# Prompt-chunk value rows shared between VectorE and TensorE, and a seven-slot row ring in phase two

## The chip, the core and the metric

The kernel runs on one NeuronCore of a Trainium2 chip. The metric is the device time of one execution in microseconds (us). Five engines run their own instruction streams and meet at semaphores: TensorE (PE, matrix products into eight PSUM banks), VectorE (DVE), ScalarE (ACT), GpSimd (POOL, which here only issues indirect DMAs) and SyncE (SP, which issues the plain DMAs). All DMAs share the core's 16 DMA engines.

## The reference

One step of a hybrid layer, with the same weights for a prompt of 128 tokens and a latent sequence of 512 tokens. What matters here is cut to:

```python
h = rmsnorm(x) * (1 + sc_a) + sh_a
q, k, v, xr, xg, ga, gr = split(h @ w_in)           # 1024, 256, 256, 1024 x 4 columns
a_out = attention(q, k, v) @ w_attn_o               # latent: windowed, rotary, cached keys
r_out = (rg_lru(conv(xr)) * gelu(xg)) @ w_rnn_o     # two directions
x = x + g_a * ((sigmoid(ga) * a_out + sigmoid(gr) * r_out) @ w_out)
h = rmsnorm(x) * (1 + sc_f) + sh_f
# PEER, in chunks of 128 tokens: 8 heads x top 16 = 128 experts per token
act = gelu(sum_d u_tab[eidx][.., d] * h[d])         # 128 dot products per token
y = sum_k (g * act)[k] * v_tab[eidx[k]]             # 128 weighted rows per token
x = x + g_f * y;  out = rmsnorm(x)
```

u_tab and v_tab have 16384 rows of 1024 float32 values. So each chunk needs 128 gathers of u ("a u row": one indirect DMA that brings 4 KB to each of 128 partitions, 0.524 MB) and 128 gathers of v ("a v row", the same size). There are five chunks: chunk 0 is the prompt, chunks 1 to 4 are the latent tokens.

## The kernel before

The program is written out engine by engine (SP, PE, ACT, DVE, POOL), and the order of each is the order of the text. It has three parts.

**Phase one** (prompt, to 416 us of the profile) and **phase two** (latent tokens, 417 to 1256 us) run the same dense stages. In phase two they are: the LRU stage (417 to 621 us: for each j of 8, the products xr and xg, a convolution, the gates, two scans), the first merge (gr and ro products, then the eight q products, 621 to 791 us), attention (791 to 918 us), the second merge (ga and ao, 918 to 1031 us), the output product with the second norm (1031 to 1109 us), and the head stage (pq products and top-k of chunk 1, from 1109 us).

Weights come in tiles of 1 MB (two products of 128 columns each) into WR = 4 buffers w_tile, taken in turn by the list `tiles`. SP loads them in the order of that list; `load_tile` (L470 and L472) first waits until the last product that read the buffer's earlier tile is full. What else SP issues stands in the same queue: ahead of the tile xr 4 of phase two it waits for the routing of chunk 0, loads the LRU weights (`load_lru`, L492), stores part of the adaLN result (L520) and reads it back (L522). The gates of the LRU stage (L651) wait for those LRU weights.

The 128 u rows and 128 v rows of chunk 0 are worked off during phase two, between other work of VectorE. GpSimd fetches them into RING0 = 5 slots `ring0`: three in h2_all and two in ring0_more. `serve(n)` on VectorE takes the next n rows: a u row is a dot product of 128x1024 (L1186), a v row a multiply-add of 128x1024 into one of two accumulators, gf_row and final_row (L1191, L1195). The u rows end with the first merge; the v rows follow: six for each of the eight attention units, 16 ahead of the second merge, six behind each of its eight outputs, two behind each of the first eight column blocks of the output product.

In phase two the value projection v is computed in the LRU stage at j = 6 and 7 (L665), on TensorE just ahead of the gates of j - 1.

**The tail** gathers the rows of chunks 1 to 4. It has five steps, [u1], [u2, v1], [u3, v2], [u4, v3], [v4], in the list `steps`; `turns` spells out the order of the rows, alternating within a step. `by` says who works a row: u rows VectorE (L1209), v rows TensorE, as two products of a diagonal matrix of the weights with the row (L843; ScalarE writes the diagonal in `diags`), of chunk 4 every second v row VectorE (L1217). GpSimd fetches in the order of `turns` into RING = 18 slots: four in attn, two in ring0_more, eight in the weight buffers and four in featT. The first EARLY = 36 turns use only six slots, since the weight buffers are still in use, and are fetched during the head stage. Each step but the last two also routes the next chunk on VectorE (`route`, twelve pieces, the rows of the step spread between them).

Of the kernel before, what the change touches and what calls it, by code (L numbers as in the profile page):

```python
# [11 lines left out]
P = 128  # L12
# [24 lines left out]
def hybrid_step(nc, ins, outs, ada_scratch):  # L37
# [67 lines left out]
    for ph in PHASES:  # L105
# [24 lines left out]
        for m in range(AHEAD):  # L130
            unit((ph, "gr", m), m % AHEAD)
        output_units("gr", "ro")
# [57 lines left out]
    for ph in PHASES:  # L190
        def output_tiles(a, o):
            for m in range(0, AHEAD, 2):
                tile((ph, a, m), (ph, a, m + 1))
            for m in range(0, KD, 2):
# [9 lines left out]
        if ph:  # L204
            tile((ph, "k"), (ph, "k", NKV - 1))
            tile((ph, "v"), (ph, "v", NT[1] // 2 - 1))
# [14 lines left out]
    slot = {key: i % WR for i, key in enumerate(tiles)}  # L221
    fill = {key: i // WR + 1 for i, key in enumerate(tiles)}
# [25 lines left out]
    SOFT_AT = 96  # L248
# [4 lines left out]
    EARLY_ROWS = 2  # L253


    turns = [(*step[n % len(step)], n // len(step)) for step in steps for n in range(len(step) * SLOTS)]
# [16 lines left out]
    RING0 = 5  # L273
    assert NT[0] == 1

    with ExitStack() as ctx:
# [95 lines left out]
        ring0 = [h2_all[:, c, :] for c in range(C1 + 1, NCH)] + [ring0_more[:, i, :] for i in range(2)]  # L372
        assert len(ring0) == RING0
# [75 lines left out]
        def _(sp_):  # L449
# [61 lines left out]
            for ph in PHASES:  # L511
                lo = tiles.index((0, "xr", 0)) + 1 if ph == 0 else tiles.index((1, "xr", 0))
                hi = tiles.index((1, "xr", 0)) if ph == 0 else len(tiles)
                for key in tiles[lo:hi]:
# [12 lines left out]
                    if key == (ph, "out", 0):  # L527
# [6 lines left out]
                        sp_.dma_start(ffn_row, ins["norm_ffn_g"][0].partition_broadcast(P)).then_inc(rows_in, 16)  # L534
                    load_tile(key)
# [20 lines left out]
        def _(pe):  # L556
# [61 lines left out]
            for ph in PHASES:  # L618
# [34 lines left out]
                for j in range(LB):  # L653
# [3 lines left out]
                    if ph and j >= LB - NKV:  # L657
# [3 lines left out]
                        wv_ = arrived((ph, "v"))  # L661
                        u = open_unit((ph, "v", i))
                        for t in range(2):
                            for k in range(KD):
                                last = nc.tensor.matmul(u[:, t * KVW:(t + 1) * KVW],  # L665
                                                        hT[:, k, (2 * i + t) * P:(2 * i + t + 1) * P], wv_[:, k, :],
                                                        start=(k == 0), stop=(k == KD - 1))
                        close_unit((ph, "v", i), last)
# [16 lines left out]
                for m in range(AHEAD):  # L685
                    merge_gate("gr", m)
                others_left()
# [146 lines left out]
            for turn, (table, c, k) in enumerate(turns):  # L834
# [3 lines left out]
                if k == 0 and c - C1 >= 2:  # L838
# [844 lines left out]
```

## Time and profile before

| | us |
|---|---|
| three runs | 2762.9, 2771.8, 2772.73 |
| median | 2771.8 |
| the profiled execution | 2771.76 |
| its span in the trace | 2769.7 |

| engine | busy us | share of the span |
|---|---|---|
| TensorE products | 1941.6 | 70% |
| VectorE | 1726.2 | 62% |
| GpSimd | 1458.9 | 53% |
| ScalarE | 464.7 | 17% |

The span is the time from the first to the last instruction of the trace; about 2 us of the execution lie around it. The kernel moves 803.72 MB, 671.17 MB of it by GpSimd's row gathers. No engine is busy throughout, and what bounds the kernel changes with the stage, so the table of stages is the view to start from. In it each engine has its busy time and the number of its instructions in a stretch, and behind them stand the TensorE clock that was granted (1.00 is full speed), the mean busy share of the DMA engines, and the rate in GB/s. "Idle before" and "<-" name the time that an engine waited and what ended the wait.

### The profile page before, as it was taken

The numbers are of one execution on the slowest core, as the hardware profiler recorded it, in microseconds if no ns is written. First come the engines' busy times: TensorE is split into PE (matmuls) and PEld (weight loads), VectorE is DVE, ScalarE is ACT, GpSimd is POOL, SyncE is SP. The second block draws the span as 40 slices with busy tenths as digits, with TensorE's granted clock in tenths as the row PEclk, the third lists the DMA queues.
The fourth block names the chain that finished last, engine by engine and source line by source line (L and its number), as shares of the span: only waits on it lengthen the run. The fifth ranks groups of instructions, "written<-read, shape, count | busy, mean of one in ns | idle before, by whom it ended". The sixth has DMA issues, their size and how long they took to land.

```text
span 2769.7 us, 19693 instructions
## 1 busy us (share of the span) xinstructions
PE 1941.6 (70%) x5863; PEld 961.5 (35%) x5863; DVE 1726.2 (62%) x3577; ACT 464.7 (17%) x1065; POOL 1458.9 (53%) x1284
## 2 busy tenths in 40 slices
PE   6788649999686978980007666666666776776766
PEld 2578534444255437440002222222222222222222
DVE  1331586976789678599997656565556644444544
ACT  0441203550023000110001111111111111111111
POOL 0000002326625552236777777777777777777774
PEclk9899779999898989995559999989998998899897
DMA  9567436569956895446988999989999999999996
GB/s 287 186 225 240 145 122 213 189 199 343 340 178 217 308 364 176 149 155 240 328 269 323 364 343 366 353 333 351 362 364 368 362 377 369 357 367 371 371 386 249
DMA packets 310372, 803.72 MB, mean 290 GB/s; under 512 B 23230, under 2 KB 142830, under 8 KB 310260
## 3 DMA queue, kind: packets, MB, share of 16 engines
q0 software_dynamic: 184320, 671.17, 66.4%
q1 hardware_dynamic: 125948, 131.31, 14.6%
q8 instruction: 48, 0.79, 0.1%
q14 instruction: 56, 0.46, 0.0%
HBM read 799.44 MB, written 2.94 MB: 290 GB/s over the span
## 4 chain that ended last, share of the span: by engine, by line
DVE 24%; PE 23%; POOL 17%; DMA 15%; issue 14%; ACT 3%; DVEq 1%; another core or an unknown queue 1%; SPq 0%; PEldq 0%; ACTq 0%; PEld 0%; POOLq 0%
PE bank L843 11%; POOL big L1611 10%; PE bank L625 8%; DMA big<-in_peer_v_dram,eidx 7%; POOL attn L1611 3%; DVE big L1209 3%; POOL ring_more L1611 3%; ACT work L866 2%; DMA ring_more<-in_peer_u_dram,eidx 2%; PE bank L609 2%; DVE attn L1209 2%; DMA ring_more<-in_peer_v_dram,eidx 2%; DMA attn<-in_peer_v_dram,eidx 2%; DMA h_all<-in_peer_u_dram,eidx 1%; PE bank L799 1%
## 5 line engine op out<-in xcount | busy, mean ns | idle before, releaser
L843 PE MATMUL bank<-big,work 128*128 128x512 f32 x1196 | 607.7, 643 | 477.4 <-ACT work L866 238.6
L625 PE MATMUL bank<-big 128*128 128x128 f32 (+1 forms) x2336 | 677.9, 452 | 67.9 <-DVEq L1095 34.9
L1209 DVE CUSTOM_DVE_ANT_0 big<-big,h_all 128x1024 f32<-128x1024 f32 x319 | 383.1, 1225 | 283.1 <-DMA big<-in_peer_u_dram,eidx 250.5
L843 PEld LDWEIGHTS bank<-big,work 128*128 128x128 f32 x1196 | 222.7, 201 | 858.5 <-issue 777.7
L625 PEld LDWEIGHTS bank<-big 128*128 128x128 f32 x2336 | 374.7, 202 | 358.2 <-issue 336.9
L1611 POOL DMA_INDIRECT big<-in_peer_v_dram,eidx x341 | 388.8, 1140 | 130.5 <-issue 85.6
L1611 POOL DMA_INDIRECT big<-in_peer_u_dram,eidx x319 | 351.0, 1100 | 115.4 <-issue 94.8
L1611 POOL DMA_INDIRECT h_all<-in_peer_u_dram,eidx x78 | 93.2, 1195 | 555.6 <-DVEq L1557 420.2
L866 ACT ACTIVATE work<-ident,gw 128x128 f32<-128x128 f32 x448 | 175.9, 402 | 1071.6 <-PE bank L843 589.4
L843 PE MATMUL bank<-attn,work 128*128 128x512 f32 x400 | 209.2, 654 | 87.9 <-issue 43.3
L1611 POOL DMA_INDIRECT attn<-in_peer_u_dram,eidx x129 | 152.0, 1178 | 161.0 <-DVEq L1295 77.1
L1209 DVE CUSTOM_DVE_ANT_0 attn<-attn,h_all 128x1024 f32<-128x1024 f32 x129 | 155.4, 1225 | 105.9 <-DMA attn<-in_peer_u_dram,eidx 92.0
L1611 POOL DMA_INDIRECT ring_more<-in_peer_u_dram,eidx x114 | 135.7, 1191 | 106.9 <-DVE dots L1186 53.7
L1611 POOL DMA_INDIRECT ring_more<-in_peer_v_dram,eidx x108 | 119.6, 1107 | 92.8 <-DVE gf_row L1195 38.6
L1611 POOL DMA_INDIRECT attn<-in_peer_v_dram,eidx x115 | 129.4, 1126 | 47.5 <-issue 27.1
L843 PEld LDWEIGHTS bank<-attn,work 128*128 128x128 f32 x400 | 75.4, 203 | 217.8 <-issue 190.4
L843 PE MATMUL bank<-ring_more,work 128*128 128x512 f32 x196 | 103.9, 656 | 41.4 <-DMA ring_more<-in_peer_v_dram,eidx 22.7
L1611 POOL DMA_INDIRECT h_all<-in_peer_v_dram,eidx x76 | 89.0, 1171 | 74.2 <-DVE gf_row L1195 39.9
L866 ACT ACTIVATE work<-bank 128x128 f32<-128x128 f32 (+2 forms) x120 | 52.1, 434 | 438.7 <-PE bank L625 168.5
L1209 DVE CUSTOM_DVE_ANT_0 ring_more<-ring_more,h_all 128x1024 f32<-128x1024 f32 x64 | 77.7, 1224 | 56.2 <-DMA ring_more<-in_peer_u_dram,eidx 50.5
L1186 DVE CUSTOM_DVE_ANT_0 h_all<-h_all 128x1024 f32<-128x1024 f32 x78 | 95.0, 1224 | 24.7 <-DMA h_all<-in_peer_u_dram,eidx 21.5
L1217 DVE SCALAR_TENSOR_TENSOR mix_region<-big,gw,mix_region 128x1024 f32<-128x1024 f32 x42 | 53.9, 1287 | 60.6 <-DMA big<-in_peer_v_dram,eidx 53.9
(210 smaller groups left out, 1983.8 us busy)
## 6 DMA issues: line engine op xcount, KB each, us to landing
big<-in_w_in_dram SPq DMA_DIRECT2D x44, 1024.0 KB, 7.3
big<-in_w_ada_dram SPq DMA_DIRECT2D x24, 1024.0 KB, 5.5
big<-in_peer_w_q_dram SPq DMA_DIRECT2D x16, 1024.0 KB, 5.7
big<-in_w_rnn_o_dram SPq DMA_DIRECT2D x8, 1024.0 KB
big<-in_w_attn_o_dram SPq DMA_DIRECT2D x8, 1024.0 KB, 7.3
big<-in_w_out_dram SPq DMA_DIRECT2D x8, 1024.0 KB, 14.7
big<-in_peer_v_dram,eidx POOLq DMA_INDIRECT x341
big<-in_peer_u_dram,eidx POOLq DMA_INDIRECT x319
```

The costliest lines, as they stand in the source:

```text
L609: last = nc.tensor.matmul(u[0:2, 0:TC], cond[:, k, :], w[:, k, :], start=(k == 0), stop=(k == KD - 1))
L625: last = nc.tensor.matmul(u[:, 0:n], w[:, k, col:col + P], src[:, k, 0:n], start=(k == 0), stop=(k == KD - 1))
L799: last = nc.tensor.matmul(u[:, 0:TC], mixT[:, k, t * P:(t + 1) * P], w[:, k, :], start=(k == 0), stop=(k == KD - 1))
L843: last = nc.tensor.matmul(psum[2 * (c % 2) + i][:, :], diag[:, (n - 1) % DIAGS, :], ring[r][:, i * 512:(i + 1) * 512], start=(k == 0), sto ...
L866: return nc.scalar.activation(out, in_, func, **kw)
L1186: V.tensor_tensor_reduce(ring0[r], ring0[r], h2_all[:, 0, :], 1.0, 0.0, ALU.mult, ALU.add, dots[:, s_:s_ + 1]).then_inc(slot0_used, 1)
L1209: V.tensor_tensor_reduce(ring[r], ring[r], h2_all[:, c, :], 1.0, 0.0, ALU.mult, ALU.add, dots[:, k:k + 1]).then_inc(row_used["vector"], 1)
L1217: V.scalar_tensor_tensor(a_, ring[r], gw[:, c, k:k + 1], a_, ALU.mult, ALU.add)\
L1611: g.indirect_dma_start(dst, None, ins["peer_" + table][0], bass.IndirectOffsetOnAxis(ap=eidx[:, c, k:k + 1], axis=0)).then_inc(landed, 16)
```

## The change

1. **v rows of chunk 0.** `FRONT_V = SLOTS // 2`: only the first 64 v rows of chunk 0 are served in phase two. The other 64 become turns of the tail's first step, spread between the u rows of chunk 1 behind the first 36 turns, and are worked by TensorE like the other v rows. The first step has 192 turns in place of 128. VectorE adds the sum of its own 64 rows as before (`add_sums(0, acc0)`) and that of TensorE's at the end of the first step (`add_peer(0)`, new). The serve counts in the text are not changed, so the 64 rows are used up with the attention units and the 16 behind them.
2. **Seven slots.** RING0 goes from 5 to 7. The two new slots lie in the fourth weight buffer, so in phase two the tiles use only three buffers (WR1 = 3) until the last output tile, `out` 3, which takes the fourth and waits until all rows in front of the tail are worked off.
3. **The value projection of phase two** moves from j = 6 and 7 of the LRU stage behind the first four gr products, and its tile in the list with it.
4. ScalarE's `diags` goes by turns in place of one chunk's slots, and its exponential for the next chunk stands 22 turns behind the routing piece that feeds it.

The diff, cut to its core:

```diff
             if ph and j >= LB - NKV:
                 unit((ph, "k", j - LB + NKV), 2 * ((j + 1) % 2))
-                unit((ph, "v", j - LB + NKV), 2 * ((j + 1) % 2) + 1)
...
+        if ph:
+            for i in range(NT[1] // 2):
+                unit((ph, "v", i), 4 + i)
         output_units("gr", "ro")
...
-    slot = {key: i % WR for i, key in enumerate(tiles)}
-    fill = {key: i // WR + 1 for i, key in enumerate(tiles)}
+    WR1 = 3
+    slot, fill, fills_of, in_slot, tile_before = {}, {}, [0] * WR, [None] * WR, {}
+    front_at, out_at = tiles.index((1, "xr", 0)), tiles.index((1, "out", D // TC - 1))
+    for i, key in enumerate(tiles):
+        b = i % WR if i < front_at else (i - front_at) % WR1 if i < out_at else WR1 if i == out_at else (i - out_at - 1) % WR
+        fills_of[b] += 1
+        slot[key], fill[key], tile_before[key] = b, fills_of[b], in_slot[b]
+        in_slot[b] = key
...
+    FRONT_V = SLOTS // 2
...
+    late_v = SLOTS - FRONT_V
+    first_turns = [("u", C1, k) for k in range(EARLY)]
+    for i in range(SLOTS - EARLY):
+        first_turns.append(("u", C1, EARLY + i))
+        n0, n1 = (j * late_v // (SLOTS - EARLY) for j in (i, i + 1))
+        first_turns += [("v", 0, FRONT_V + k) for k in range(n0, n1)]
...
-    RING0 = 5
+    RING0 = 7
+    FRONT_ROWS = SLOTS + FRONT_V
...
+        ring0 += [big[:, WR1 * TILE + i * D:WR1 * TILE + (i + 1) * D] for i in range(2)]
...
             def load_tile(key):
-                i = tiles.index(key)
-                if i >= WR:
-
-                    u = last_unit[tiles[i - WR]]
+                if tile_before[key] is not None:
+                    u = last_unit[tile_before[key]]
                     sp_.wait_ge(bank_full[bank[u]], use[u])
...
+                    if key == tiles[out_at]:
+                        sp_.wait_ge(slot0_used, RING0 + FRONT_ROWS)
                     load_tile(key)
...
-                    if s_ is None or s_ == 2 * SLOTS or (s_ == SLOTS and not gelu0[0]):
+                    if s_ is None or s_ == SLOTS + FRONT_V or (s_ == SLOTS and not gelu0[0]):
                         return
...
                 merge("ga", "ao", KD)
+                serve(2 * SLOTS)
...
                 if step is steps[0]:
                     dve.wait_ge(final_in, 48)
+                    add_peer(0)
                     final(0, hot[:, 0:D])
```

**SyncE at the start of phase two.** `big<-in_w_in_dram` are weight tiles, here xr 0, xg 0, xr 2, xg 2; `mix_region<-in_lru` the LRU weights; a bank in brackets is the product that the load waits for. Before:

```order
L472 DMA big<-in_w_in_dram 128x8x256 [waits bank_full5] x2
L472 DMA big<-in_w_in_dram 128x8x256 [waits bank_full2]
L472 DMA big<-in_w_in_dram 128x8x256 [waits bank_full5]
L492 DMA mix_region<-in_lru_w_a_dram 128x8x128 [waits route_ready]
L492 DMA mix_region<-in_lru_w_a_dram 128x8x128
L492 DMA mix_region<-in_lru_w_i_dram 128x8x128 x2
```

and now:

```order
L499 DMA big<-in_w_in_dram 128x8x256 [waits bank_full5]
L499 DMA big<-in_w_in_dram 128x8x256 [waits bank_full2]
L499 DMA big<-in_w_in_dram 128x8x256 [waits bank_full5]
L499 DMA big<-in_w_in_dram 128x8x256 [waits bank_full2]
L519 DMA mix_region<-in_lru_w_a_dram 128x8x128 [waits route_ready]
L519 DMA mix_region<-in_lru_w_a_dram 128x8x128
L519 DMA mix_region<-in_lru_w_i_dram 128x8x128 x2
```

The fourth tile, xg 2, stands in the same place, but it waited for a product of phase one (bank 5) and now goes into the buffer of xr 0: it waits for bank 2, the product xr of j = 1 in phase two, and the LRU weights stand behind it.

**VectorE at the end of the 16 rows ahead of the second merge.** L1195 and L1230 are v rows of chunk 0; the pair L1429, L1430 (now L1464, L1465) merges one of the eight outputs. Before:

```order
L1195 SCALAR_TENSOR_TENSOR final_row<-h_all,gw,final_row 128x1024
L1429 SCALAR_TENSOR_TENSOR work<-work,bank 128x512
L1430 TENSOR_TENSOR mix_region<-mix_region,work 128x512
L1195 SCALAR_TENSOR_TENSOR gf_row<-h_all,gw,gf_row 128x1024
L1195 SCALAR_TENSOR_TENSOR final_row<-ring_more,gw,final_row 128x1024
L1195 SCALAR_TENSOR_TENSOR gf_row<-ring_more,gw,gf_row 128x1024
L1195 SCALAR_TENSOR_TENSOR final_row<-h_all,gw,final_row 128x1024
L1195 SCALAR_TENSOR_TENSOR gf_row<-h_all,gw,gf_row 128x1024
L1195 SCALAR_TENSOR_TENSOR final_row<-h_all,gw,final_row 128x1024
L1429 SCALAR_TENSOR_TENSOR work<-work,bank 128x512
L1430 TENSOR_TENSOR mix_region<-mix_region,work 128x512
```

and now:

```order
L1230 SCALAR_TENSOR_TENSOR final_row<-h_all,gw,final_row 128x1024
L1464 SCALAR_TENSOR_TENSOR work<-work,bank 128x512
L1465 TENSOR_TENSOR mix_region<-mix_region,work 128x512
L1464 SCALAR_TENSOR_TENSOR work<-work,bank 128x512
L1465 TENSOR_TENSOR mix_region<-mix_region,work 128x512
```

The six rows behind each merge are gone, and so are the 16 in the output stage.

**GpSimd at the 37th turn of the tail.** `eidx` are the expert numbers; in brackets who must have worked off the slot's earlier row. Before:

```order
L1611 DMA big<-in_peer_u_dram,eidx 128x1024 [waits tiles_left]
L1611 DMA big<-in_peer_u_dram,eidx 128x1024 x11
L1611 DMA attn<-in_peer_u_dram,eidx 128x1024 [waits vector_row_used,head_ready]
L1611 DMA attn<-in_peer_u_dram,eidx 128x1024 [waits vector_row_used] x3
L1611 DMA ring_more<-in_peer_u_dram,eidx 128x1024 [waits vector_row_used] x2
L1611 DMA big<-in_peer_u_dram,eidx 128x1024 [waits vector_row_used] x10
```

and now, some twenty fetches further on:

```order
L1649 DMA big<-in_peer_u_dram,eidx 128x1024 [waits vector_row_used]
L1649 DMA big<-in_peer_v_dram,eidx 128x1024 [waits vector_row_used]
L1649 DMA big<-in_peer_u_dram,eidx 128x1024 [waits tensor_row_used,head_ready]
L1649 DMA attn<-in_peer_v_dram,eidx 128x1024 [waits vector_row_used]
L1649 DMA attn<-in_peer_u_dram,eidx 128x1024 [waits tensor_row_used]
```

Where only u rows stood, about two v rows stand among three u rows, and the slots pass between VectorE and TensorE.

## Rows read from the trace of the kernel before

**Rows 1.** Stages: busy (x count) of PE, PEld, DVE, ACT, POOL; clock, DMA, GB/s.

```profile
417.00:621.00 204.00, 196.59 (x477) 92.52 (x478) 158.96 (x236) 94.01 (x132) 60.11 (x53) 0.97 0.64 204
621.00:757.00 136.00, 115.69 (x260) 50.23 (x258) 94.13 (x155) 5.70 (x9) 88.84 (x73) 0.94 0.94 335
...
918.00:1031.00 113.00, 96.37 (x224) 42.48 (x224) 83.80 (x74) 6.59 (x10) 63.67 (x58) 0.95 0.97 354
1031.00:1109.00 78.00, 65.45 (x288) 56.50 (x288) 63.72 (x98) 4.33 (x12) 23.69 (x18) 0.89 0.56 183
...
1271.00:1457.00 186.00, 0.41 (x1) 0.44 (x2) 176.69 (x430) 3.37 (x9) 145.64 (x110) 0.50 0.89 304
...
1480.00:1821.00 341.00, 234.89 (x467) 82.12 (x465) 202.05 (x452) 47.13 (x116) 266.47 (x235) 0.96 0.96 359
...
2201.00:2567.00 366.00, 257.89 (x513) 97.57 (x514) 164.83 (x273) 52.78 (x133) 270.03 (x257) 0.92 0.97 369
```

**Rows 2.** Timeline of SyncE, start of phase two: start, us, what.

```profile
419.64 0.99 SPq L492 DMA_DIRECT2D mix_region<-in_lru_w_a_dram  x2
420.68 3.11 SPq L492 DMA_DIRECT2D mix_region<-in_lru_w_i_dram  x2
423.83 5.76 SPq L520 DMA_DIRECT2D ada_scratch<-h_all  x1
...
440.59 0.38 SPq L472 DMA_DIRECT2D big<-in_w_in_dram  x1
```

**Rows 3.** DMA issues, whole program: KB each, median us to landing.

```profile
mix_region<-in_lru_w_i_dram SPq DMA_DIRECT2D x4, 512.0 KB, 10.7
```

**Rows 4.** The same view, 580 to 720 us.

```profile
big<-in_w_in_dram SPq DMA_DIRECT2D x7, 1024.0 KB, 12.7
```

**Rows 5.** Timeline of TensorE in the LRU stage.

```profile
447.26 3.60 PE L651 MATMUL bank<-work,mix_region 128*128 128x512 f32 x8
...
557.61 23.22 PE L625 MATMUL bank<-big 128*128 128x512 f32 x48 [7.14 <-DVEq L1095]
580.66 7.07 PE L665 MATMUL bank<-big 128*128 128x256 f32 x32
```

**Rows 6.** Timeline of VectorE; in brackets the idle time before.

```profile
594.04 0.69 DVE L1397 SCALAR_TENSOR_TENSOR work<-work 128x512 f32<-128x512 f32 x1 [7.80 <-ACT work L866]
...
634.79 0.68 DVE L1427 SCALAR_TENSOR_TENSOR mix_region<-work,bank 128x512 f32<-128x512 f32 x1
```

**Rows 7.** Waits of VectorE, 621 to 757 us: us, times, longest.

```profile
DVE h_all L1186 <- DMA h_all<-in_peer_u_dram,eidx: 21.5, 24, 3.2
DVE ring_more L1186 <- DMA ring_more<-in_peer_u_dram,eidx: 17.5, 15, 3.5
```

**Rows 8.** Timeline of TensorE, second merge to second norm.

```profile
918.15 96.37 PE L625 MATMUL bank<-big 128*128 128x512 f32 x224 [0.26 <-issue]
1031.11 30.72 PE L799 MATMUL bank<-big,mix_region 128*128 128x256 f32 x128 [16.59 <-DVEq L1432]
...
1083.36 1.97 PE L791 MATMUL bank<-ident,h_all 128*128 128x128 f32 x8 [6.84 <-DVE h_all L1525]
```

**Rows 9.** Groups of VectorE, 918 to 1109 us: count, busy, mean ns, idle.

```profile
L1195 DVE SCALAR_TENSOR_TENSOR gf_row<-h_all,gw,gf_row 128x1024 f32<-128x1024 f32 x24 | 31.0, 1290 | 13.8 <-DMA h_all<-in_peer_v_dram,eidx 7.2 <-ACTq L861 5.1 <-DVE mix_region L1430 1.3
...
L1430 DVE TENSOR_TENSOR mix_region<-mix_region,work 128x512 f32<-128x512 f32 x8 | 5.5, 692 | 0.3
```

**Rows 10.** Timeline of GpSimd in the tail's first step and behind it.

```profile
1282.95 0.94 POOL L1611 DMA_INDIRECT big<-in_peer_u_dram,eidx  x1 [0.30 <-issue]
...
1287.77 1.99 POOL L1611 DMA_INDIRECT big<-in_peer_u_dram,eidx  x1 [0.30 <-issue]
...
1466.25 1.68 POOL L1611 DMA_INDIRECT big<-in_peer_u_dram,eidx  x1 [7.10 <-DVE dots L1209]
```

**Rows 11.** As rows 1, shorter stretches.

```profile
960.00:980.00 20.00, 20.00 (x48) 8.79 (x47) 13.99 (x12) 0.60 (x1) 9.03 (x10) 1.00 1.04 400
...
2650.00:2700.00 50.00, 30.98 (x60) 11.31 (x60) 23.62 (x19) 4.84 (x12) 37.93 (x37) 0.89 1.01 385
```

More of the change, by code:

```diff
@@ L253, in hybrid_step @@
     EARLY_ROWS = 2
-    turns = [(*step[n % len(step)], n // len(step)) for step in steps for n in range(len(step) * SLOTS)]
+    late_v = SLOTS - FRONT_V
[4 more added lines that the diff above has]
+        first_turns += [("v", 0, FRONT_V + k) for k in range(n0, n1)]
+    step_turns = [first_turns] + [[(*step[n % len(step)], n // len(step)) for n in range(len(step) * SLOTS)]
+                                  for step in steps[1:]]
+    turns = [turn for part in step_turns for turn in part]
+    diffs_at, begin = {}, 0
+    for step, part in zip(steps, step_turns):
+        done = EARLY_ROWS * (2 * PH - 2) if begin == 0 else 0
+        if step[0][0] == "u" and step[0][1] + 1 < NCH:
+            diffs_at[step[0][1] + 1] = begin + done + (len(part) - done) * PH // PIECES
+        begin += len(part)
+    u_end = {c: n for n, (table, c, k) in enumerate(turns) if table == "u" and k == SLOTS - 1}
     taken = {"vector": 0, "tensor": 0}
@@ L272, in hybrid_step @@
     last_by_tensor = {c: k for (table, c, k), b in zip(turns, by) if b == "tensor"}
-    RING0 = 5
+    first_by_tensor = {c: SLOTS - len([1 for (_, c_, _), b in zip(turns, by) if b == "tensor" and c_ == c])
+                       if c == 0 else 0 for c in last_by_tensor}
+    RING0 = 7
+    FRONT_ROWS = SLOTS + FRONT_V
     assert NT[0] == 1
@@ L1052, in _, with diags @@
                     soft(0)
-            def diags(c, k0, k1):
-                for turn, (table, c_, k) in enumerate(turns):
-                    if by[turn] != "tensor" or c_ != c or not k0 <= k < k1:
+            def diags(t0, t1):
+                for turn in range(t0, t1):
+                    table, c, k = turns[turn]
+                    if by[turn] != "tensor":
                         continue
@@ L1064, in _ @@
             soft(C1)
-            for step in steps:
+            first = 0
+            for step, part in zip(steps, step_turns):
                 v_chunk = [c for table, c in step if table == "v"]
@@ L1069, in _ @@
                     act.wait_ge(gw_ready, c - C1 + 1)
-                    diags(c, 0, SOFT_AT)
+                end = first + len(part)
                 if u_chunk and u_chunk[0] + 1 < NCH:
+                    middle = diffs_at[u_chunk[0] + 1] + SOFT_LAG
+                    diags(first, middle)
                     soft(u_chunk[0] + 1)
-                for c in v_chunk:
-                    diags(c, SOFT_AT, SLOTS)
+                    diags(middle, end)
+                else:
+                    diags(first, end)
+                first = end
                 for c in u_chunk:
@@ L1577, in _ @@
             first = 0
-            for step in steps:
-                n_turns = len(step) * SLOTS
+            for step, part in zip(steps, step_turns):
                 if step is steps[-1]:
@@ L1582, in _ @@
                         link(V.memset(a_, 0.0))
-                left = n_turns - (next_turn[0] - first)
+                start = next_turn[0]
+                left = first + len(part) - start
                 if step[0][0] == "u" and step[0][1] + 1 < NCH:
```

52 lines of the change are left out of this document (27 added, 25 removed).

## The prediction

> **What bounds the kernel now.** I begin with the table of stages, since no engine is busy throughout, and look in each stage for the resource that has no pause [rows 1]. In the tail from 1480 us on it is the row traffic: 235 rows are issued from 1480 to 1821 us at a DMA share of 0.96 and 359 GB/s, 257 from 2201 to 2567 us at 0.97 and 369 GB/s, while VectorE and TensorE have gaps. That is 341 / 235 = 1.451 us and 1.424 us a row; a row is 0.524 MB. The tail's first step, 1271 to 1457 us, is another case: VectorE works 176.7 of 186 us, TensorE nothing, 110 rows are issued (92 of its own and 18 ahead), and DMA stands at 0.89 and 304 GB/s. So it is bound by VectorE, yet DMA has little left. Of phase two I read three places. In the first merge (621 to 757 us) VectorE waits 39.0 us for u rows [rows 7] with DMA at 0.94. In the second merge (918 to 1031 us) TensorE runs 96.37 us without a pause and then waits 16.59 us for VectorE [rows 8]. In the second norm it waits 6.84 us more for VectorE [rows 8].
>
> The sum is made against the profiled execution, 2771.76 us with a span of 2769.7 us; the median of the runs is 2771.8 us, so a difference in the span is one in the median.
>
> **What leaves phase two.** 64 v rows of 1.29 us [rows 9] are 82 us of VectorE, but only what TensorE waits for is on the path.
>
> - Second merge: 48 rows go. VectorE keeps the 16 ahead of it and eight merges of about 1.4 us. TensorE's 96.37 us stay and become the bound; behind its last product one merge remains, some 2 us. The wait of 16.59 us falls to about 2: **-14.5** (between -16.6 and -10).
> - Output stage: 16 rows go, and the wait of 6.84 us with them: **-6.8** (between -6.8 and -2). The last norm has no cover, before or after.
>
> **Start of phase two.** Weight tiles turn over three buffers, so xg 2 can't be loaded ahead: it waits for the product xr of j = 1. The time of that product is seen in the issue at 440.59 us, which waited for the same one [rows 2]. Behind xg 2 in SyncE's queue stand the LRU weights, which so far went out at 419.64 us. Now: 440.59 + 0.38 for xg 2, the last two of the four LRU loads issued from 442.0 us on (they begin 1.04 us behind the first, and their two issues take 3.11 us), landing 10.7 us later [rows 3], so 453 to 456 us. The gates that need them started at 447.26 us [rows 5]. VectorE and ScalarE have nothing else to do for j = 0, and the chain of the LRU stage starts there: **+6** (between +3 and +10). Behind this wait in the queue stand the store and read-back of the adaLN part, 11.7 us [rows 2], and xr 4, which is needed only two j later.
>
> **Value projection.** It has two units, each of 32 products; the second took 7.07 us [rows 5], and the first does the same work. The first, a j earlier, costs nothing now, since TensorE has a pause of 7.14 us behind it [rows 5]. The second is followed by the gates with no pause, and VectorE waited 7.80 us for what hangs on them [rows 6]: **-7**. The two units, 14.1 us, now stand ahead of the first ro product. TensorE reaches it at about 635 us, so that the first merge on VectorE goes from 634.79 us [rows 6] to about 642 us.
>
> **First merge.** That delay is one of an engine that is not the bound there: VectorE needs 72 rows in the stretch, and these come at the rate of DMA (0.94 busy, 335 GB/s with the weight tiles [rows 1]). Ring slots fill meanwhile: seven in place of five are two rows, 3 us, ahead. The best end: all 39 us of row waits vanish, then TensorE decides, with 136 - 115.7 = 20.3 us of idle time [rows 1] less the 14.1 us of both units, and some 6 us of products at the low clock behind pauses: -12. The worst: the delay of 7 us passes through, and a tile is late. Three buffers give gr 6 a lead of two products, 13.8 us (eight products of 96.37 / 14 = 6.88 us each take turns [rows 8]), and a tile took 12.7 us to land here [rows 4]: +8. I take **-2**, nearest to the DMA share. In the second merge the same lead exists, but the row traffic is gone by then.
>
> Phase two in sum: -14.5 - 6.8 + 6 - 7 - 2 = **-24** (between -41 and about 0).
>
> **What enters the tail.** 64 more rows in the first step, 33.6 MB. 174 rows are then to be issued where 110 were. At the rate of the next step, which has the same mixture of u and v rows and the same routing, 1.451 us [rows 1], they take 252.5 us, +66.5. At the stretch's own rate, 186 / 110 = 1.69 us, 294 us, +108. One thing separates these: GpSimd's issue lasts 145.64 / 110 = 1.32 us there against 266.47 / 235 = 1.13 us in the next step; single ones take 0.94 or 1.99 us [rows 10]. VectorE was busy 0.95 there and 0.59 in the next. With its 177 to 200 us of work over some 265 us it will be at about 0.73, four tenths of the way; of 1.69 us some 0.08 is waiting for slots, so I take 1.451 + 0.4 x (1.61 - 1.451) = 1.51 us: 263 us, **+77**. Against it stands the pause at the end of the step, where GpSimd waited 7.10 us for a slot [rows 10]: it then runs behind VectorE, not ahead, and the pause goes: **-7**. Together **+70** (between +59 and +101).
>
> The rest costs nothing: TensorE's 64 rows at about 2 to 4 us fit into a step in which it does nothing; ScalarE's 64 diagonals too; `add_peer(0)`, some 3 us of VectorE at the end of the step, lies under the rows that GpSimd issues ahead. The new wait on ScalarE for the routing's exponential holds back diagonals only, four of which are ahead. Later steps have the same rows as before.
>
> **Two rules of the Trainium skill against this.** The rows show 400 GB/s from 960 to 980 us and 385 GB/s from 2650 to 2700 us [rows 11]. The Trainium skill, DMA: Bandwidth & Descriptors, Where 436 GB/s comes from, puts the limit of one core's HBM reads at about 358 GB/s; by that the 174 rows would take 255 us, an estimate, and the term would be +62 in place of +70. The measured 385 decides, but the direction agrees: nothing is left for 64 rows at no cost.
>
> GpSimd's issue is longest where VectorE is busiest [rows 1]. The Trainium skill, GPSIMD Engine Reference, Key points, says that GpSimd shares its SBUF interfaces with VectorE and contends with VectorE instructions that have two SBUF inputs, which the dot products are. The averages agree; the single issues do not settle it, as 0.94 and 1.99 us stand close together [rows 10]. It is the first rival.
>
> **Sum.** 2769.7 - 24 + 70 = 2816 us of span, **2817 us** for the execution.
>
> **Rivals.**
>
> - *VectorE holds GpSimd back.* While VectorE works, rows can't be issued faster than in the first step now: 1.61 to 1.69 us. For: that step had almost no slot waits and still no better rate. Against: u rows that come late leave VectorE pauses. Tail +94 to +101: about 2845 us.
> - *Three buffers starve TensorE.* Tiles land later than a lead of 13.8 us in both merges, some 5 us at three or four places: about 2832 us.
> - *Not slower: VectorE's first step covers the new rows.* Place: 1271 to 1457 us. VectorE needs its 200 us anyway, and if rows come at GpSimd's shortest pace, 0.94 + 0.30 = 1.24 us [rows 10], 174 of them take 216 us: +30 - 7, with -24 about 2771 us. At the 1.31 us of 400 GB/s it is 2783 us. It decides from about 1.3 us a row. Against: no stretch of the tail has it.
> - *Faster: phase two gives back all 82 us.* It would take a second merge paced by VectorE throughout; TensorE's unbroken 96.37 us say no. 82 us less the 21 counted above are 61 us more: 2817 - 61 = about 2756 us.
> - *It doesn't do what it says:* seven slots bring nothing since the rate of DMA, not their number, holds the rows. That is inside my -2.
>
> **Chances.** My forecast 0.68, GpSimd held back 0.10, starved TensorE 0.10, covered 0.08, faster 0.04. The range goes over the bounds of the terms: low 2771.8 + 59 - 41 = 2790, high with the first rival 2771.8 + 101 - 24 = 2849. Half a per cent is 13.9 us, about what a measurement of this kernel can tell from no change. Slower by more: 0.68 + 0.10 + 0.10 = 0.88; within: 0.08; faster: 0.04.
>
> **What would show it.** In the changed profile: the first gates of phase two at about 453 us; no wait at the value projection, and VectorE's wait at j = 6 about 1 us; TensorE's wait behind the second merge about 2 us in place of 16.59; the tail starting some 24 us earlier; its first step 240 to 260 us long in place of 186, VectorE waiting for DMA in it, 174 rows issued at 1.5 us. I am wrong if the first step stays near 200 us, or if phase two shortens by more than 41 us.

## The result, and the profile after

| | before | after |
|---|---|---|
| median of 10 runs, us | 2770.08 | 2806.59 |
| lowest and highest | 2761.42, 2781.3 | 2796.35, 2815.58 |
| the profiled execution | 2771.76 | 2791.82 |
| its span | 2769.7 | 2789.9 |

The ratio after to before is 1.0131, with a 95% interval of 1.0109 to 1.0153: some 36 us slower. The forecast was 46 us slower. The profiled execution of after is faster than all its ten timed runs, so its 20 us of difference are read stage by stage below, and beside those of kernels that share a stage with it.

TensorE's timeline first. The columns are those of [rows 5] and [rows 8], and the lines answer to them; L713 is the value projection at its new place.

```profile
419.57 30.38 PE L654 MATMUL bank<-big 128*128 128x512 f32 x64 [17.80 <-DVEq L1134]
455.52 5.46 PE L680 MATMUL bank<-work,mix_region 128*128 128x512 f32 x8 [5.58 <-DMA mix_region<-in_lru_w_i_dram]
...
567.42 22.98 PE L654 MATMUL bank<-big 128*128 128x512 f32 x48 [13.74 <-DVEq L1130]
...
625.06 13.98 PE L713 MATMUL bank<-big 128*128 128x256 f32 x64
638.88 110.03 PE L654 MATMUL bank<-big 128*128 128x512 f32 x256
755.60 29.62 PE L654 MATMUL bank<-big 128*128 128x512 f32 x64 [6.69 <-DVEq L1130]
...
916.95 96.37 PE L654 MATMUL bank<-big 128*128 128x512 f32 x224 [0.26 <-issue]
1015.03 27.89 PE L829 MATMUL bank<-big,mix_region 128*128 128x256 f32 x128 [1.71 <-DVEq L1467]
```

Four things are to be seen. The gates of j = 0 wait 5.58 us for the LRU weights. Both value units are gone from the LRU stage; the first had stood ahead of TensorE's pause there, and without it the pause has grown from 7.14 us to 13.74. VectorE's wait of 7.80 us [rows 6] has become 0.89 us, as forecast. The first merge has one pause of TensorE, of 6.69 us, where it had three (10.23, 4.24 and 6.41 us). Behind the second merge TensorE waits 1.71 us in place of 16.59.

SyncE's timeline shows the LRU weights behind xg 2, which answers to [rows 2]:

```profile
443.11 0.37 SPq L499 DMA_DIRECT2D big<-in_w_in_dram  x1
443.52 2.07 SPq L519 DMA_DIRECT2D mix_region<-in_lru_w_a_dram  x2
445.64 4.37 SPq L519 DMA_DIRECT2D mix_region<-in_lru_w_i_dram  x2
```

The stages of after, columns as in [rows 1]; the last two are the first and the second step of the tail, cut where GpSimd issues their first rows (the 37th turn opens the first):

```profile
621.00:757.00 136.00, 129.31 (x332) 63.16 (x331) 97.46 (x161) 7.26 (x11) 100.37 (x73) 0.98 0.94 347
...
918.00:1031.00 113.00, 111.29 (x297) 55.96 (x296) 35.90 (x42) 5.64 (x9) 9.23 (x9) 1.00 0.42 144
...
1243.70:1473.50 229.80, 139.25 (x247) 50.12 (x248) 173.31 (x413) 23.86 (x61) 177.05 (x156) 0.87 0.95 353
1473.50:1848.20 374.70, 262.92 (x514) 96.10 (x513) 230.49 (x523) 53.38 (x134) 282.77 (x256) 0.93 0.96 360
```

The same two steps of the kernel before, cut in the same way:

```profile
1271.60:1425.70 154.10, 0.00 (x0) 0.00 (x0) 147.34 (x370) 0.31 (x1) 120.94 (x92) 0.50 0.90 310
1425.70:1817.30 391.60, 252.12 (x502) 89.83 (x503) 250.38 (x566) 54.45 (x134) 301.72 (x256) 0.93 0.94 344
```

The first step has 64 rows more and takes 75.7 us more, 1.473 us a row (229.8 / 156). The second has the same rows and takes 16.9 us less. In the second merge DMA stands at 0.42: what was taken out of phase two left the channel empty there and came back where it is full.

The whole span by stages, in us, from the starts of the same products and row fetches in the two traces:

| stage | before | after | difference | forecast |
|---|---|---|---|---|
| to the first product of phase two | 417.0 | 419.6 | +2.6 | 0 |
| to the first gates | 30.2 | 36.0 | +5.7 | +6 |
| to the first gr product | 147.6 | 142.0 | -5.6 | -7 |
| first merge, to the first scores | 196.2 | 192.1 | -4.1 | -2 |
| attention | 119.3 | 119.6 | +0.3 | 0 |
| second merge | 120.7 | 105.8 | -14.9 | -14.5 |
| output and norm | 78.6 | 66.4 | -12.2 | -6.8 |
| tail, first and second step | 545.7 | 604.6 | +58.9 | +70 |
| tail, third to last step's last fetch | 925.0 | 922.1 | -2.8 | 0 |
| last fetch to the end | 27.4 | 19.6 | -7.8 | 0 |

The head stage with its first 36 turns, which takes 162.0 and 162.2 us, is left out. The last line says nothing of the change: over all the kernels of this study, whose ends have the same rows, it lies between 17.4 and 29.5 us.

### The profile page after: what moved, and what is told of

It is laid out like the page before. It is cut to its first block, busy times and chain, and to the rows that moved or that the text cites. A ratio compares the mean times of both kernels' runs of the same rounds, so it can differ in the third digit from the quotient of the medians.

```text
span 2789.9 us, 20219 instructions
## 1 busy us (share of the span) xinstructions
PE 2081.6 (75%) x6119; PEld 1013.5 (36%) x6119; DVE 1652.3 (59%) x3516; ACT 488.4 (18%) x1129; POOL 1428.9 (51%) x1284
## 3 DMA queue, kind: packets, MB, share of 16 engines
q1 hardware_dynamic: 125948, 131.31, 14.5%
## 4 chain that ended last, share of the span: by engine, by line
PE 29%; POOL 23%; issue 16%; DVE 16%; DMA 10%; ACT 3%; another core or an unknown queue 2%; DVEq 1%; SPq 1%; ACTq 0%; POOLq 0%
POOL big L1649 14%; PE bank L654 12%; PE bank L873 10%; DMA big<-in_peer_v_dram,eidx 6%; POOL attn L1649 5%; POOL ring_more L1649 3%; PE bank L829 3%; ACT work L896 2%; PE bank L638 2%; DMA attn<-in_peer_v_dram,eidx 1%; POOL h_all L1649 1%; DMA ring_more<-in_peer_v_dram,eidx 1%; DVE attn L1244 1%; DVE work L1500 1%
## 5 line engine op out<-in xcount | busy, mean ns | idle before, releaser
L873 PE MATMUL bank<-big,work 128*128 128x512 f32 x1368 | 704.4, 650 | 355.5 <-DMA big<-in_peer_v_dram,eidx 192.1
L873 PEld LDWEIGHTS bank<-big,work 128*128 128x128 f32 x1368 | 257.9, 203 | 799.5 <-issue 721.7
L1649 POOL DMA_INDIRECT big<-in_peer_v_dram,eidx x403 | 448.7, 1114 | 166.3 <-issue 108.8
L1649 POOL DMA_INDIRECT big<-in_peer_u_dram,eidx x355 | 382.4, 1077 | 137.6 <-issue 103.0
L896 ACT ACTIVATE work<-ident,gw 128x128 f32<-128x128 f32 x512 | 200.0, 400 | 1287.6 <-PE bank L873 609.1
L1649 POOL DMA_INDIRECT h_all<-in_peer_u_dram,eidx x56 | 73.1, 1306 | 502.2 <-DVEq L1593 422.7
L873 PE MATMUL bank<-attn,work 128*128 128x512 f32 x452 | 236.3, 656 | 98.6 <-DMA attn<-in_peer_v_dram,eidx 49.3
L1649 POOL DMA_INDIRECT ring_more<-in_peer_v_dram,eidx x82 | 93.8, 1144 | 48.3 <-issue 23.1
L873 PEld LDWEIGHTS bank<-ring_more,work 128*128 128x128 f32 x228 | 44.4, 211 | 132.5 <-issue 121.5
L638 PE MATMUL bank<-big,siluT 128*2 128x256 f32 x384 | 89.5, 393 | 3.1 <-DMA big<-in_w_ada_dram 3.1
```

The costliest lines, as they stand in the source:

```text
L638: last = nc.tensor.matmul(u[0:2, 0:TC], cond[:, k, :], w[:, k, :], start=(k == 0), stop=(k == KD - 1))
L873: last = nc.tensor.matmul(psum[2 * (c % 2) + i][:, :], diag[:, (n - 1) % DIAGS, :], ring[r][:, i * 512:(i + 1) * 512], start=(k == first_b ...
L896: return nc.scalar.activation(out, in_, func, **kw)
L1649: g.indirect_dma_start(dst, None, ins["peer_" + table][0], bass.IndirectOffsetOnAxis(ap=eidx[:, c, k:k + 1], axis=0)).then_inc(landed, 16)
```

## The experiments

My theory in the first four: phase two gives back little, because only what TensorE waited for was on the path; the 64 rows cost their traffic in the tail, less what VectorE's slow first step covered. The rivals were a fixed price for each row, starvation by three weight buffers, and GpSimd held back by VectorE. Ratios are to the kernel before on the same chip.

**1. The value projection alone.** The kernel before with part 3 of the change.

```diff
-                unit((ph, "v", j - LB + NKV), 2 * ((j + 1) % 2) + 1)
...
             unit((ph, "gr", m), m % AHEAD)
+        if ph:
+            for i in range(NT[1] // 2):
+                unit((ph, "v", i), 4 + i)
```

> The kernel before with part 3 of the change alone (the value projection of phase two behind the first four gr products; five slots, four weight buffers, all 128 v rows in front of the tail). My theory: the LRU stage loses the 7 us of the second projection unit, the delay of the first ro product is absorbed in the first merge's waits for u rows, about 2763 us against 2770. Rival: the first merge gives the 7 us back, 2770 us. In the trace: gates of the LRU stage at unchanged times (30 us behind the start of phase two), VectorE's 7.80 us wait gone.

Measured: 1.0002 (0.998 to 1.0025). The rival holds. The LRU stage did lose its 7 us (140.6 us from gates to gr), but the first merge took 206.4 us in place of 196.2. TensorE in that merge, and VectorE's waits from 621 to 757 us (us, times, longest), which answer to [rows 7]:

```profile
742.87 9.64 PE L628 MATMUL bank<-big 128*128 128x512 f32 x16 [8.00 <-DVEq L1098]
762.02 29.18 PE L628 MATMUL bank<-big 128*128 128x512 f32 x64 [9.52 <-DVEq L1098]
```

```profile
DVE h_all L1189 <- DMA h_all<-in_peer_u_dram,eidx: 22.2, 23, 3.2
DVE ring_more L1189 <- DMA ring_more<-in_peer_u_dram,eidx: 17.5, 15, 3.3
```

VectorE waits 39.7 us for u rows, where it waited 39.0 before the move: the delay isn't taken up by those waits. My theory would have needed a ratio of 0.9975, just outside the interval.

**2. Five slots and four buffers.** The changed kernel without part 2.

```diff
-    WR1 = 3
+    WR1 = WR
...
-    RING0 = 7
+    RING0 = 5
```

> The changed kernel without part 2: 64 v rows late, value projection moved, but five slots and four weight buffers. My theory: the first gates of phase two come 30 us behind its first product in place of 36, so -6 us; two slots less in the first merge cost some 2 us; together about 2802 us against 2806. If three weight buffers starved TensorE it would be below 2796 us; if the two slots carried the first merge, above 2810 us.

Measured: 1.0122 (1.0089 to 1.0156), where the whole change has 1.0131. The gates came 29.4 us behind the first product, 6.5 us earlier than in after; the first merge took 202.0 us, 9.9 us longer. Part 2 gives with one hand what it takes with the other. The times alone can't tell that from "no effect"; the stages do. Nor did three buffers starve TensorE: in after's first merge it has no wait for a tile. Slots and buffers change together in this run, so it doesn't tell the gain of the slots from an effect of the later tile loads.

**3. The 64 late rows left out.** They are neither fetched nor added.

```diff
-        first_turns += [("v", 0, FRONT_V + k) for k in range(n0, n1)]
...
-                    add_peer(0)
```

> The changed kernel with the 64 late v rows neither fetched nor worked (half of the prompt chunk's weighted rows is left out of the result, and their addition with it). It gives the price of these rows alone. My theory: the first step falls back to VectorE's pace (about 1.68 us a row), so that the saving is 60 to 70 us: 2740 us. If every row cost its 1.47 us, 94 us: 2712 us. If the first step had covered them: above 2790 us.

Measured: 0.9885 (0.9855 to 0.9914). Against 1.0131 that is 0.0246 x 2756 = 68 us for 64 rows, inside my 60 to 70 and far from 94 and from nothing; with the two intervals it is known to some 10 us. The first step is back at 152.5 us for 92 rows, with VectorE busy 0.96 of it:

```profile
1249.70:1402.20 152.50, 0.00 (x0) 0.00 (x0) 146.30 (x367) 0.31 (x1) 115.61 (x93) 0.50 0.89 312
```

**4. LRU weights ahead of xg 2.**

```diff
+                    if key == (1, "xg", 2):
+                        sp_.wait_ge(route_ready, CH0[ph])
+                        load_lru()
                     if key == (1, "xr", 4):
-                        sp_.wait_ge(route_ready, CH0[ph])
-                        load_lru()
```

> The changed kernel with the four LRU weight loads issued ahead of the tile xg 2 in SyncE's queue. My theory: the first gates follow the first product of phase two by 30 us in place of 36, and the stages behind follow: 2800 us against 2806. If another wait takes its place (xg 2 itself, or the pause of TensorE before gates 6 and 7), 2806 us.

Measured: 1.0077 (1.0050 to 1.0103), against 1.0131. SyncE issues the last of these loads at 419.38 us and the gates follow the first product by 29.4 us, 6.5 us earlier, and every later stage of phase two with them. The ratios differ by 15 us, though, where I expected 6. The other 9 us are not explained by this edit: its tail's first two steps, 600.8 us, lie within the scatter of kernels with the same rows (604.6 and 614.5).

**5 to 7. Fewer late rows.** On top of 4, with 112, 104 and 96 rows in front.

```diff
-    FRONT_V = SLOTS // 2
+    FRONT_V = 112
```

> The changed kernel with the LRU weights issued first and 112 v rows in front of the tail, 16 late (the second merge has its six rows behind each output again, the output stage none). My theory (the first step is bound by VectorE up to some 20 late rows and pays 1.47 us for each beyond): phase two -10 before the second merge, 0 in it, -12 in the output stage, perhaps +3 for the last output tile, which waits for the last row; tail 0. Together 20 us under the kernel before. Rival (each late row costs the same, 68 us / 64 = 1.06 us): -22 + 17 = 5 us under it. First step: 155 to 160 us against 154.

> The same with 104 v rows in front, 24 late. My theory: second merge -11 (eight rows of 1.4 us), output stage -12, stages before -10; first step 116 rows at 1.47 us = 171 us, +17, and the second step -12: 28 us under the kernel before. Rival (1.06 us for each late row): -33 + 25 = 8 us under it.

> The same with 96 in front, 32 late. My theory: second merge -15, output stage -12, stages before -10; first step 124 rows at 1.47 us = 183 us, +29, second step -14: 22 us under the kernel before. Rival (1.06 us for each late row): -37 + 34 = 3 us under it.

| late rows | ratio (95%) | in us | expected | phase two to the head | first and second step | us a row |
|---|---|---|---|---|---|---|
| 0 (before, and runs 1 and 3) | | | | 692.7 | 540.9 (538.4 to 545.7) | 1.554 |
| 16 | 0.9926 (0.9898 to 0.9955) | -20 | -20 | 666.6 | 547.7 | 1.505 |
| 24 | 0.9947 (0.9926 to 0.9968) | -15 | -28 | 666.0 | 549.3 | 1.477 |
| 32 | 0.9966 (0.9943 to 0.9989) | -9 | -22 | 659.5 | 565.4 | 1.488 |
| 64 (after, and runs 2 and 4) | 1.0131 | +36 | | 661.9 | 606.6 (600.8 to 614.5) | 1.472 |

Phase two is that of the kernel before and of after alone. The columns in us are of one trace each, and kernels with the same rows scatter by 7 to 14 us in them. The first 24 late rows add 8 us, the next 40 add 57 us, 1.43 us each. So the shape that I had assumed is there: VectorE's step covers the first rows, and behind that each pays the tail's rate. VectorE's share of the first step says the same without the scatter: it is busy 0.95 of it with 16 and with 24 late rows, 0.88 with 32 and 0.75 with 64.

The sizes were missed with 24 and 32 late rows, by 13 us each. With 24, phase two gave back 26.7 us in place of 33: the output stage took 69.2 us, not the 66.4 of after, the stages ahead of it gave 8 us and not 10, and the second merge gave 9.6 and not 11. Its trace is also of its fastest execution, 12 us under its median, so the tail's price in the median is nearer to 12 us than to the 8 of the trace; I had said 5. With 32, phase two gave back 33.2 us in place of 37, and the first two steps grew by 24.6 us in place of 15. By their intervals all three still beat the kernel before, by less than one per cent, and the rival of one price for all rows (5, 8 and 3 us under it) lies outside each interval, with 32 only just. Neighbours in the table can't be told from each other. The first step with 16, VectorE's at 165.42 of 174.1 us:

```profile
1245.40:1419.50 174.10, 55.80 (x60) 17.59 (x60) 165.42 (x406) 5.02 (x13) 141.19 (x109) 0.56 0.91 322
```

**8. The two slots priced.** 112 rows in front, with the edit of run 2.

> The kernel with 112 v rows in front, with five slots and four weight buffers in place of seven and three (the LRU weights go out in time by themselves). It prices the two slots in the whole time. My theory: first merge 202 to 206 us in place of 192, second merge the 121 us of the kernel before in place of 115, so 10 to 16 us slower than with seven slots, 5 to 10 us under the kernel before. Rival (slots bring nothing, the DMA rate holds the rows): 20 us under the kernel before, like the version with seven.

Measured: 1.0001 (0.9976 to 1.0025), 20 us slower than with seven slots, more than the 10 to 16 that I expected. First merge 208.1 us against 192.5, second merge 120.5 against 114.4. Over all runs with the value projection moved, the first merge took 202.0 to 208.1 us with five slots (three kernels) and 191.8 to 198.4 with seven (ten kernels). The waits in the first merge of after say why. VectorE's answer to [rows 7]:

```profile
DVE h_all L1221 <- DMA h_all<-in_peer_u_dram,eidx: 7.0, 15, 0.7
DVE big L1221 <- DMA big<-in_peer_u_dram,eidx: 6.9, 10, 1.9
DVE ring_more L1221 <- DMA ring_more<-in_peer_u_dram,eidx: 4.6, 10, 0.6
```

GpSimd's waits for slots in the same stretch, before and after:

```profile
POOL h_all L1611 <- DVE dots L1186: 20.1, 13, 5.7
POOL ring_more L1611 <- DVE dots L1186: 19.0, 15, 2.6
```

```profile
POOL h_all L1649 <- DVE dots L1221: 11.3, 1, 11.3
POOL big L1649 <- DVE dots L1221: 6.3, 2, 5.7
```

With five slots VectorE waited 39.0 us for rows while GpSimd waited 39.1 us for slots; with seven it is 18.5 and 17.6 us, and DMA moved 347 GB/s there in place of 335. So the round trip of five slots held the rows, not the rate of DMA: a slot is freed, fetched, filled and worked before it serves again. VectorE waits for TensorE in their place, 16.9 us in that stretch, behind the two value units. In every kernel here five slots go with four weight buffers and seven with three, so the 20 us are the price of the pair; only the waits speak for the slots.

**9 to 12. What sets the tail's 1.47 us a row.** The prediction took it for DMA's rate. In after the fetches of GpSimd themselves are nearly without a pause: 282.77 / 256 = 1.105 us each, 0.30 us between two, that is 1.405 of 1.464 us. Single fetches beside VectorE's dot products (both timelines, one stretch):

```profile
1883.96 1.99 POOL L1649 DMA_INDIRECT big<-in_peer_v_dram,eidx  x1 [0.31 <-issue]
1886.25 1.99 POOL L1649 DMA_INDIRECT big<-in_peer_u_dram,eidx  x1 [0.30 <-issue]
1888.55 0.93 POOL L1649 DMA_INDIRECT big<-in_peer_v_dram,eidx  x1 [0.30 <-issue]
1889.78 0.93 POOL L1649 DMA_INDIRECT big<-in_peer_u_dram,eidx  x1 [0.30 <-issue]
```

```profile
1883.92 1.22 DVE L1244 CUSTOM_DVE_ANT_0 attn<-attn,h_all 128x1024 f32<-128x1024 f32 x1
1885.06 1.22 DVE L1244 CUSTOM_DVE_ANT_0 attn<-attn,h_all 128x1024 f32<-128x1024 f32 x1
1886.21 1.22 DVE L1244 CUSTOM_DVE_ANT_0 ring_more<-ring_more,h_all 128x1024 f32<-128x1024 f32 x1
1887.42 1.23 DVE L1244 CUSTOM_DVE_ANT_0 big<-big,h_all 128x1024 f32<-128x1024 f32 x1
1888.57 0.29 DVE L1345 MAX8 mix_region<-big 128x8 f32<-128x128 f32 x1
```

Beside dot products two fetches take 1.99 us, beside the routing's short instructions 0.93. Over the second step of after, of 256 fetches the 88 that began with VectorE idle took 0.94 us, none over 0.95; the 112 that began while a dot product ran took 1.29 on average, 49 of them over 1.2; the 56 that began under something else took 0.99, 7 of them over 1.2. The Trainium skill, GPSIMD Engine Reference, Key points, says that GpSimd contends with VectorE instructions that have two SBUF inputs; by that rule the long fetches belong to the dot products, and these rows agree.

To part the two limits I halved each, at the same number of rows.

```diff
-                        V.tensor_tensor_reduce(ring[r], ring[r], h2_all[:, c, :], 1.0, 0.0, ALU.mult, ALU.add,
+                        V.tensor_tensor_reduce(ring[r][:, 0:w_], ring[r][:, 0:w_], h2_all[:, c, 0:w_], 1.0, 0.0, ALU.mult, ALU.add,
...
-                fetch(table, c, k, ring[r], row_in[r])
+                if table == "v":
+                    fetch_half(c, k, ring[r], row_in[r])
+                else:
+                    fetch(table, c, k, ring[r], row_in[r])
```

> The changed kernel with the dot products of chunk 1's u rows, from the 37th turn on, over the first 512 of 1024 elements (the other half is left out of the result), so that VectorE works some 0.5 in place of 0.75 of the first step; the same rows are fetched. My theory (the rows' DMA traffic sets the pace): first step unchanged, 228 to 232 us for 156 rows, GpSimd's issue about 1.1 us. Rival (VectorE's dot products hold GpSimd back): the step falls towards 1.35 us a row, 210 us, and the mean issue by a tenth or more.

> The changed kernel with every v row of the tail fetched at half its width (2 KB for each partition in place of 4 KB; the other half of the weighted rows is left out of the result); as many indirect DMAs as before. My theory (bytes set the pace of the tail): the second to fourth steps, half of whose rows are v rows, fall from 375 towards 0.75 x 375 = 281 us, as far as VectorE's 230 us lets them; the first step, 64 of whose 156 rows are halved, falls from 230 towards 183 us. Rival (GpSimd's issues set it: 1.1 us each and 0.3 us between them): second to fourth steps at 256 x 1.4 = 358 us, first step 218 us.

> The changed kernel with the dot products of all the tail's u rows (from the 37th turn on) over 512 of 1024 elements; all rows are fetched whole. By the single issues of the changed kernel's trace, GpSimd's fetch takes 0.95 us where VectorE does nothing and about 1.4 us where a dot product is running when it starts. My theory now (two limits side by side: GpSimd's issue at 1.10 + 0.30 = 1.40 us and the bytes at 0.524 MB / 365 GB/s = 1.44 us): the issue falls to 1.0 us, but the bytes stay, so the second and third steps take 365 to 370 us, 256 rows at 1.43 to 1.44. Rival (GpSimd's issue alone sets the pace): 256 x 1.3 = 333 us each.

> The same, and the v rows at half width besides. My theory (two limits): neither holds any more; the issue at 1.0 + 0.3 = 1.3 us is next, the bytes at 0.393 MB / 365 GB/s = 1.08 us are below it: second and third steps 256 x 1.3 = 333 us in place of 375, first step 156 x 1.3 = 203 us in place of 230. Rival (a third thing sets 1.45 us a row, since neither half alone changed it, such as the rows' number or TensorE's chain): still 365 to 378 us and 225 to 236 us.

Third step, 1860 to 2200 us, columns as in [rows 1]; in turn after, half v rows, half dots in all steps, and both:

```profile
1860.00:2200.00 340.00, 241.27 (x469) 86.58 (x469) 209.20 (x482) 47.03 (x118) 261.38 (x233) 0.93 0.96 359
```

```profile
1860.00:2200.00 340.00, 229.62 (x461) 80.22 (x460) 208.86 (x483) 50.64 (x124) 269.93 (x231) 0.98 0.84 268
```

```profile
1860.00:2200.00 340.00, 247.90 (x488) 96.71 (x487) 152.55 (x501) 47.28 (x121) 233.74 (x236) 0.88 0.95 364
```

```profile
1860.00:2200.00 340.00, 240.40 (x476) 93.75 (x476) 157.35 (x507) 47.52 (x122) 236.17 (x236) 0.88 0.83 273
```

| | first step | second | third | a fetch in it | stops in it |
|---|---|---|---|---|---|
| after | 229.9 | 374.7 | 375.6 | 1.12 | 10 |
| half v rows | 236.1 | 378.8 | 377.7 | 1.17 | 0 |
| half dots, first step alone | 224.6 | 389.0 | 382.8 | 1.11 | 20 |
| half dots, all steps | 226.3 | 369.2 | 367.6 | 0.99 | 35 |
| both | 224.9 | 371.6 | 371.1 | 1.01 | 36 |

(All in us, of one execution each. A fetch: its mean time in the third step. Stops: what GpSimd's pauses there add up to beyond the 0.3 us between any two fetches. 256 fetches with their 0.3 us, and the stops, make up the step in each line.)

Run 9 fell between its two expectations, nearer to mine: 224.6 us, with DMA at 360 GB/s. But the rival's other sign came true, the mean fetch fell from 1.13 to 0.99 us, and GpSimd stopped for 23 us in that step, where it was 5 in after. Run 10 refuted my "bytes set the pace": with a quarter of the bytes gone nothing was won, since 231 fetches at 1.17 + 0.30 us fill the 340 us. In run 11 the steps took the 365 to 370 us that I expected of two limits side by side, and DMA stayed at 0.95 and 364 GB/s. That was luck. The step isn't filled by bytes: GpSimd stopped for 35 us in it. Run 12 took away a quarter of the bytes besides, and its steps and stops are the same within the scatter, 371 us where I expected 333; its rival, a third thing, holds.

How little is won is seen beside that scatter. The second and third steps took 369 to 389 us in the four kernels with 64 late rows that have whole rows and whole dot products there, so the 5 to 8 us of run 11 may be nothing. The first step is clearer: 224.6 to 226.3 us in the three kernels with short dot products, 229.9 to 237.4 in the four with whole ones.

That bytes are not what binds can be seen in the packets of the row queue, too. If packets are taken in order, 144 to a row, a row of after's second step has landed 5.4 us behind the start of its fetch on average and 7.0 at most; in the first step before, at 310 GB/s, it was 5.5, and in run 11, at 364, between 5.3 and 5.5. No queue grows ahead of the DMA engines, although their busy share is 0.96. So what fills the tail is GpSimd's fetches, 1.41 us with the space between them, and 0.05 us a row of stops. Faster fetches bring longer stops, and what lies behind these is a third limit. Its gaps look like this (run 12):

```profile
1911.56 0.40 ACT L896 ACTIVATE work<-ident,gw 128x128 f32<-128x128 f32 x1 [10.80 <-issue]
1912.01 3.78 PE L873 MATMUL bank<-ring_more,work 128*128 128x512 f32 x4 [8.25 <-issue]
...
1914.36 0.09 DVE L1347 MATCH_VALUE_LOAD mix_region<-mix_region,big 128x8 f32 x1 [4.42 <-remote]
...
1918.55 0.29 DVE L1349 MAX8 mix_region<-work 128x8 f32<-128x128 f32 x1 [3.58 <-issue]
...
1920.87 0.95 POOL L1654 DMA_INDIRECT big<-in_peer_v_dram,eidx  x1 [6.19 <-issue]
```

Between 1901 and 1919 us ScalarE, TensorE and VectorE stand still for 3.6 to 10.8 us at a time, with no releaser that the records name ("remote" is one that they don't tell), and GpSimd stops for 6.19 us. Such pauses are no product of the short dot products: in after ScalarE has two of 10.8 us, at 1560 and 1936 us. What they are is open; no run here parts it.

## Why the prediction was right, and where its parts were not

- **Second merge**, -14.5: measured -14.9, with TensorE's 96.37 us unchanged and 1.71 us of waiting left.
- **Output stage**, -6.8: measured -12.2, outside the bounds I gave. The wait went as forecast, but I priced it as a wait alone. Before, TensorE's granted clock was 0.90, 0.95 and 0.82 over the three stretches of this stage (cut at 1061.7 and 1083.3 us); after, it was 1.00, 1.00 and 0.91 (cut at 1042.8 and 1057.5 us), and 128 of its products took 27.89 us in place of 30.72. Together with the 15.44 us that became 13.98 that is 4.3 of the missing 5.4 us. The 16.59 us pause ahead of the stage was a part of its price.
- **LRU weights**, +6: measured +5.7, and 6.5 us less again in run 4.
- **Value projection**, -7, and **first merge**, -2: the sum of these two stages was -9.7 us in this trace, close to the forecast, but by luck: two errors cancel. "That delay is one of an engine that is not the bound there" was false: with five slots the move cost the merge 10.2 us (run 1). "Seven in place of five are two rows, 3 us, ahead" was false too: the slots, with the three buffers that go with them, are worth 205.5 - 194.0 = 11.5 us in the means of the first merge and 20 us with 112 rows in front (run 8). And my last rival's "the rate of DMA, not their number, holds the rows" fell. I had read a DMA share of 0.94 as a limit on rows, while it was shared with weight tiles and left room.
- **Tail**, +77 - 7 = +70: measured +75.8 and -16.9 in this trace, +58.9; the means over kernels with the same rows give 606.6 - 540.9 = 65.7. The rate was 1.47 us a row in place of 1.51, and the 174 fetches of my sum took 258.9 us in place of 263. The pause that I expected to go did go, but one of 5.70 us stayed at 1502.55 us. The size came right because I took the rate from the next step, which has the same mixture of rows. The cause that I named for it, the row traffic, did not hold: a quarter fewer bytes changed nothing (runs 10 and 12), and it is GpSimd's fetches with their stops that fill the step.
- **The sum.** Phase two -31 by the table, tail +66 by the means: +35, against +36.5 in the medians and +46 forecast. The mis-sized terms are the output stage (5 us) and the tail (4 us by the means). The low bound of phase two was also added up wrongly: my terms give -39, not -41.

Of the rivals, GpSimd held back at 1.61 us a row did not come: VectorE is busy 0.75 of the first step and the mean fetch is 177.05 / 156 = 1.13 us. But fetches beside dot products are longer, and that is in the 1.47 us already. The Trainium skill, DMA: Bandwidth & Descriptors, Where 436 GB/s comes from, gives about 358 GB/s for one core's HBM reads. The first step moved 353 GB/s, the second 360, the third 359 and the fourth 368, so the rates lie about it. That figure would have given +62, as near to the 65.7 as my +70. Run 10 shows why it can't be taken for the one bound: at 268 GB/s the rows came no faster.

## What to carry to other kernels

A ring's worth isn't read from the DMA share of a stretch that weight loads share: compare VectorE's waits for rows with GpSimd's waits for slots, and if both are large, the round trip of the slots is the limit and more slots pay (here 39.0 and 39.1 us of waits, and 11 to 20 us for two slots, at the price of a weight buffer). Work that is moved to a stretch at its limit pays full price for all beyond the slack of the engine that holds that stretch, so move as many rows as the slack covers: with 16 of 128 moved, and the LRU weights issued first, the kernel was 20 us faster, where 64 made it 36 us slower, or 21 with that order. A busy share of DMA near 1 doesn't show that bytes set the pace: take bytes away and look. And count a pause of TensorE with the slow products behind it, not by its own length.

## What the runs showed of the hardware

- A GpSimd row fetch took 0.94 us with VectorE idle and 1.29 us on average, up to 1.99, when it began under a 128x1024 dot product of VectorE; halving the dot products brought the mean from 1.12 to 0.99 us.
- Halving the bytes of every second row took DMA's share from 0.96 to 0.84 where its bytes fell by a quarter (359 to 268 GB/s), and left the time of a step as it was.
- A row had landed 5.4 us behind the start of its fetch on average at a DMA share of 0.96, as it had (5.5 us) at 0.90 and 310 GB/s.
- With short dot products, with whole v rows or with half ones, engines stood still for 4 to 11 us at a time with no releaser in the records, and a step took 368 to 372 us where fetches alone need some 330.
